# Four up pieces in one group of products: the wide ones into four banks, then the narrow ones

## The diff under test

In the loop over the groups, and in the last group after it, two panels (four pieces) are now one call of `turned_pair`: the 64 wide products of all four pieces into the four banks, then the 64 narrow ones, with a piece's `s_used` signalled after its narrow products. The first group of each layer keeps the old order. `act_high` and `act_low` of the second pair move from step 1 to step 0. Nothing else on ACT, DVE or SP changes, nor does the ring.

```diff
--- before.py
+++ after.py
@@ -627,7 +627,6 @@
                         high(c + k + LEAD, r)
                         if k == 0:
                             scale_last_tap(l, 3, 0, r)
-                        if k == 1:
                             act_high(l, 1, 0, c - 5, r)
                         if k in (2, 4):
                             scale_last_tap(l, k // 2 - 1, 1, r)
@@ -1276,6 +1272,31 @@
                         ins = pe.matmul(psT[:, 2 * slot + m, TOK:], lo[:, kk, P * m:P * m + P], acts[:, K, 0:TOK],
                                         start=False, stop=(K == KC - 1), skip_group_check=True)
                 ins.then_inc(s_used, 1)
+
+            def turned_pair(c, q, acts, r=0):
+
+                for j in range(2):
+                    pe.wait_ge(s_added, at(q + j - 1, 4, r))
+                    for k in range(2):
+                        n = c + 2 * j + k
+                        hi = wh[:, n % RING, :].rearrange("p (k n) -> p k n", k=8)
+                        pe.wait_ge(s_high, at(n + 1, 12, r))
+                        for m in range(2):
+                            for kk in range(8):
+                                K = 8 * k + kk
+                                pe.matmul(psT[:, 2 * j + m, :], hi[:, kk, P * m:P * m + P], acts[:, K, :],
+                                          start=(K == 0), stop=False, skip_group_check=True)
+                for j in range(2):
+                    for k in range(2):
+                        n = c + 2 * j + k
+                        lo = wl[:, n % RING, :].rearrange("p (k n) -> p k n", k=8)
+                        pe.wait_ge(s_low, at(n + 1, 12, r))
+                        for m in range(2):
+                            for kk in range(8):
+                                K = 8 * k + kk
+                                ins = pe.matmul(psT[:, 2 * j + m, TOK:], lo[:, kk, P * m:P * m + P], acts[:, K, 0:TOK],
+                                                start=False, stop=(K == KC - 1), skip_group_check=True)
+                        ins.then_inc(s_used, 1)
 
             def straight_quad(c, slot, acts, k0, first, last, r=0):
 
@@ -1480,13 +1501,11 @@
                     panel(l, 0, j, B + 2 * j)
                 pe.wait_ge(s_rstd, s + 1)
                 with pe.Fori(0, NG - 2) as r:
-                    panel(l, 1, 0, B + 8, r)
-                    panel(l, 1, 1, B + 10, r)
+                    turned_pair(B + 8, Q_FFN[l] + 4, H, r)
                     down(l, 0, B + 12, r)
-                    panel(l, 1, 2, B + 16, r)
-                    panel(l, 1, 3, B + 18, r)
-                for j in range(4):
-                    panel(l, NG - 1, j, B + 116 + 2 * j)
+                    turned_pair(B + 16, Q_FFN[l] + 6, H, r)
+                for j in (0, 2):
+                    turned_pair(B + 116 + 2 * j, Q_FFN[l] + 4 * (NG - 1) + j, H)
                 down(l, NG - 2, B + 124)
                 if l == 0:
                     down(l, NG - 1, B + 128, frm=1, transposes=True)
```

## The computation

```python
def conv_ffn(h, w_up, conv_w, conv_b, w_down):
    s = h.shape[1]
    up = h @ w_up
    padded = jnp.pad(up, ((0, 0), (CONV_WIDTH - 1, 0), (0, 0)))
    conv = conv_b
    for j in range(CONV_WIDTH):
        conv = conv + padded[:, j:j + s] * conv_w[j]
    gate, val = conv[..., :D_FF], conv[..., D_FF:]
    return (jax.nn.silu(gate) * val) @ w_down

def reference(x, ...):
    for i in range(DEPTH):
        ...
        x = x + mix
        x = x + conv_ffn(rms_norm(x, norm_ffn_g[i]), w_up[i], conv_w[i], conv_b[i], w_down[i])
    return rms_norm(x, final_norm_g)
```

## The kernel as it stood

| what | value |
|---|---|
| time, median of 3 runs | 2120.16 us (2117.7 to 2120.21) |
| the profiled execution: its own time | 2120.22 us |
| its span in the profile | 2118.4 us |
| granted TensorE clock, mean | 0.998 |
| PE busy | 2099.2 us (99%) |
| DVE busy | 1456.2 us (69%) |
| ACT busy | 1043.0 us (49%) |

### One profiled run, no edit

How to read it: one execution, slowest core, us unless ns; L and a number is a source line. 1 busy time by engine, 2 the same in 40 slices (tenths; PEclk the granted TensorE clock), 3 DMA queues, 4 the chain that set the end, 5 groups by cost and what they waited for, 6 DMA issues and landing times.

```text
span 2118.4 us, 29618 instructions
## 1 busy us (share of the span) xinstructions
PE 2099.2 (99%) x11076; PEld 1808.7 (85%) x11076; DVE 1456.2 (69%) x1594; ACT 1043.0 (49%) x1077; POOL 30.4 (1%) x59
## 2 busy tenths in 40 slices
PE   8999999999999999999999999999999999999998
PEld 6888888888888888887888888888888888888886
DVE  5686486777767777676556556577777677776776
ACT  7554464445444454455444444554454444544454
POOL 0000000000000000000010000000000000000000
PEclk9999999999999999999999999999999999999999
DMA  8555465555555555654665555555555555555552
GB/s 289 186 179 199 159 202 195 195 183 194 183 197 192 184 192 185 198 183 154 189 188 179 187 186 171 192 182 192 185 192 184 198 189 187 189 187 198 188 188 100
DMA packets 317012, 397.18 MB, mean 187 GB/s; under 512 B 8693, under 2 KB 240413, under 8 KB 316829
## 3 DMA queue, kind: packets, MB, share of 16 engines
q1 hardware_dynamic: 313212, 391.27, 56.2%
q0 software_dynamic: 1056, 3.16, 0.7%
q10 hardware_dynamic: 2688, 1.99, 0.3%
HBM read 394.29 MB, written 2.11 MB: 187 GB/s over the span
## 4 chain that ended last, share of the span: by engine, by line
PE 98%; ACT 1%; DVE 0%; issue 0%; DMA 0%; DVEq 0%; ACTq 0%
PE ps_turned L1270 39%; PE ps_straight L1287 35%; PE ps_turned L1276 20%; ACT w_high L442 1%; PE ps_turned L1316 1%; PE ps_straight L1510 0%; PE ps_straight L1527 0%; DMA x<-in_x 0%; PE ps_straight L1519 0%; PE ps_straight L1387 0%; PE ps_straight L1538 0%; PE ps_turned L1466 0%; PE ps_turned L1462 0%; PE ps_straight L1466 0%; PE ps_straight L1462 0%
## 5 line engine op out<-in xcount | busy, mean ns | idle before, releaser
L812 DVE TENSOR_TENSOR w_low<-w_raw,w_high 128x2048 fp32r<-128x2048 f32 x369 | 845.7, 2293 | 307.8 <-ACT w_high L442 264.3
L442 ACT ACTIVATE w_high<-w_raw 128x2048 fp32r<-128x2048 f32 x369 | 707.3, 1919 | 536.6 <-PE ps_straight L1287 314.6
L1270 PE MATMUL ps_turned<-h_split,w_high 128*128 128x512 f32 x3584 | 857.2, 391 | 0.0
L1270 PEld LDWEIGHTS ps_turned<-h_split,w_high 128*128 128x128 f32 x3584 | 660.5, 188 | 129.5 <-issue 0.2
L1276 PEld LDWEIGHTS ps_turned<-h_split,w_low 128*128 128x128 f32 x3584 | 459.5, 191 | 17.4
L1276 PE MATMUL ps_turned<-h_split,w_low 128*128 128x256 f32 x3584 | 464.9, 283 | 0.0
L1287 PE MATMUL ps_straight<-w_high,y_split 128*128 128x512 f32 x1856 | 441.7, 390 | 0.0
L1287 PEld LDWEIGHTS ps_straight<-w_high,y_split 128*128 128x128 f32 x1856 | 346.1, 188 | 70.4
L1287 PE MATMUL ps_straight<-w_low,y_split 128*128 128x512 f32 x928 | 229.2, 389 | 0.0
L451 ACT ACTIVATE work<-ps_turned 128x512 f32<-128x512 f32 x112 | 67.0, 598 | 310.7 <-PE ps_turned L1276 272.8
L1287 PEld LDWEIGHTS ps_straight<-w_low,y_split 128*128 128x128 f32 x928 | 174.2, 188 | 36.1
(11 more groups left out here) (193 smaller groups left out, 594.3 us busy)
## 6 DMA issues: line engine op xcount, KB each, us to landing
w_raw<-in_w_up SPq DMA_DIRECT2D x176, 1024.0 KB, 5.1
w_raw<-in_w_down SPq DMA_DIRECT2D x88, 1024.0 KB, 5.0
w_raw<-in_w_in_odd SPq DMA_DIRECT2D x48, 1024.0 KB, 5.3
w_raw<-in_w_in_even SPq DMA_DIRECT2D x24, 1024.0 KB, 5.3
w_raw<-in_w_out_even SPq DMA_DIRECT2D x16, 1024.0 KB, 5.0
w_raw<-in_w_out_odd SPq DMA_DIRECT2D x16, 1024.0 KB, 5.0
x<-in_x SPq DMA_DIRECT2D x4, 512.0 KB, 9.3
work<-c_rows POOLq DMA_DIRECT2D x8, 256.0 KB, 4.3
```

The lines of the kernel that those rows point to most:

```text
L442: a.activation(wh[:, s, :], raw[:, s, :], ACT.Copy).then_inc(s_high, 1)
L812: ve.tensor_tensor(wl[:, s, :], raw[:, s, :], wh[:, s, :].bitcast(F32), ALU.subtract).then_inc(s_low, 1)
L1270: pe.matmul(psT[:, 2 * slot + m, :], hi[:, kk, P * m:P * m + P], acts[:, K, :], start=(K == 0), stop=False, skip_group_check=True)
```

## Forecast, written ahead of the run

PE was taken to bound the kernel, busy 99% of the span. Twenty new waits of 3.2 us, 63 us, on about 2120 us, with small DVE gaps perhaps adding some, gave 2184 us, between 2164 and 2202.

## Timing with the edit

Change in run time: +5.8%.

The changed kernel took 2241.97 us (median of 5 runs, 2239.55 to 2243.48) against 2120.16 us before: a ratio of 1.0577, 95% interval 1.0563 to 1.0592. It is 121.8 us slower, where 64 us were forecast. The profiled execution has a span of 2240.2 us and a mean granted clock of 0.979.

A forecast was written before the change was run, and what follows sets the result against it.

The forecast's parts named there:

- The place and the reason of the wait: Third down piece, ten downs per layer: PE waits for banks until DVE, listed behind the late first release, adds the first piece.
- The size of one wait: DVE's 17.9 us of work from 18.4 frees the banks at 36.3; PE wants them at 33.1, a wait of 3.2 us.
- The step that failed: Total cost of the down waits: 20 x 3.2 = 63 us, and small gaps between DVE's operations may add some.
- The close call at the border: Fourth bank at a border of iterations: called close, with some 0.3 us to spare.
- The order itself: Fewer changes between wide and narrow products: nothing given, as a wide one takes 228 ns and a straight one 227.

## Looking back

### Why the prediction was right about the wait and wrong about its price

**The main cause.** The changed kernel takes 2242 us, 122 us more than before, where 2184 (2164 to 2202) was forecast, because ring slots come free late. The first slot of the group ahead of the down pieces is released some 17 us into that group (751.1 against 734.1 in the trace) instead of 5.6. All ACT and DVE work that stands in the lists behind the next piece's split is pressed together after that release, and the third down piece has to wait 3.7 us for DVE's add of the first. That happens 20 times, 74.7 us by the view of waits. Around each of these waits TensorE's granted clock falls to its lower level, and the stage behind the wait runs slowly. Moving nothing but the adds of the down pieces to the front of their steps on DVE, with the products left in the new order, brought the time to 2124.6 us (ratio to the kernel before 1.0020, 1.0011 to 1.0030): the waits, the slow stages and 117 of the 122 us were gone. Keeping only the earlier split, with the old order of the products, gave 2120.18 us: the split costs nothing.

**The place and the reason of the wait: right.** The prediction followed DVE's list from the first release through four low parts, two panels, two convolutions and a product to the add, and named the third down piece as the one that waits, ten times in each layer. The trace shows just that: 20 waits, all for that add.

**The size of one wait: 3.2 us foretold, 3.7 measured.** The prediction's sum of DVE's operations was 17.9 us; from the first low part (753.15) to the end of the add (771.37) the trace has 18.2, with small gaps between dependent operations. The first low part began 3.5 us before the down products (753.15 against 756.68), not 3.8. This makes some 12 us of the miss: 74.7 against 63. (The 63 comes from unrounded terms; 20 x 3.2 is 64, which is what the forecast of 2184 adds to 2120.)

**The step that failed: an idle us of PE was priced as one us.** The prediction added the waits and nothing for what follows them. The 20 stages behind them took 5.25 to 6.8 us, 115.4 us in all, where 20 x 3.79 = 75.8 us would be due: 39.6 us lost. Fifteen took 5.25 to 5.54 us and five about 6.7. In one of the first kind the granted clock fell from 1.0 to a mean of 0.57 over 4 us; one of the second kind showed 0.50 over its first 3.2 us. The levels of this engine are 1.2 and 2.4 GHz, so this is time at the lower one. The rival reading, that DVE and the transfers slow that stage, fell: with 16 products of no use put into the wait (3.65 us of work more, 20 times) the kernel became 37.0 us faster, 2204.99 us, at a clock of 0.999. That is the clock's share almost exactly: with the wait filled, and also behind short waits, the stage takes 3.93 us at full clock, and 115.4 - 20 x 3.93 is 36.8 us. The Trainium skill, page "TensorE: Matmul & The Clock Gate", section "HAM oscillation — how this bites in real kernels", describes a kernel in which a wait ahead of each tile throttles the clock anew, so that every tile starts at half rate. This trace agrees in the main: 20 waits, 20 slow stages. But in 8 of the 20 the products begin again at full clock, and it falls up to 1.0 us later.

**The close call at the border: taken as harmless, it cost 7.2 us.** The prediction saw some 0.3 us to spare before the fourth bank at the start of an iteration. There was none: 18 of the 40 groups took 15.04 to 15.08 us for their wide products instead of 14.67. That is 18 x 0.4 us. The same loss, 7.0 us in the trace, stood alone when the adds were moved to the front.

**The order itself: a gain too small to matter.** A group takes 22.18 us where it took 22.24, so the 40 groups win about 2.4 us. That a run of products costs the same whatever its order was nearly right, and it explains the 2124.6 us of the kernel with the adds in front: 7.0 us lost at the border less 2.4 us won is 4.6 us, and 4.5 were measured.

**The account of the spans**, 121.8 us: waits 74.7, slow stages 39.6, border 7.2, less the 2.4 won, is 119.1. What is left, 2.7 us, is about what the way of counting the wait leaves out. The wait is counted from the modelled end of the last product (767.75), while products follow one another at a pitch that would have let the next start at 767.58: some 0.17 us for each of 20 waits, 3.4 us. The Trainium skill, page "Perfetto Trace Analysis", section "Tensor Engine Instruction (MATMUL, LD_WEIGHTS)", says that the profiler estimates the end of TensorE's instructions; this trace agrees: the stage that starts at 756.68 would end at 756.68 + 3.82 = 760.50, and the next one starts at 760.33.

### What to carry to other kernels

Reordering products that cost the same in any order still moves the moments at which buffers come free; write down, for each engine's fixed list, when its next buffer comes and which item behind it another engine waits for. On a kernel that keeps TensorE busy, price a wait of some us as the idle time plus a stretch at the lower clock behind it (here 3.7 us cost 5.9 on average: 117.4 us by 20). Waits of 0.35 to 1.1 us cost no clock, only some 0.3 us more than they were counted. No run here shows what a wait between 1.1 and 3.6 us costs. Before giving up such an order, look at the one item that is waited for: putting it ahead of work that nobody needs yet won back 117 of 122 us, though it made the new order no faster than the old one.

### What the runs showed of the hardware that was not expected

- Waits of 3.6 to 3.8 us were followed by a stage at the lower clock in all 20 cases; waits of 0.35 to 1.1 us (40 of them in the kernel with the adds behind the low part of their step) in none, with a mean granted clock of 0.998.
- The moment at which the clock record falls differs from wait to wait: in 12 of the 20 it falls within the last 1.0 us of the idle time, in 8 up to 1.0 us after the products have begun again (in one of these 0.57 over the 4 us behind a wait at 1.00). The time is lost behind the wait, and a view that looks for the loss only in the wait itself misses it.
- Two lengths of slow stage came out of the same wait, about 5.5 us (15 times) and about 6.7 us (5 times). The five long ones are those in which the clock fell earliest, 0.62 to 0.95 us before the products began again (in the others 0.59 us before to 1.0 us after). Why the clock falls earlier in some than in others was not settled.
